# One shared count of PSUM banks for up and down projections, and gated tiles of 352, 352 and 360 columns

### Which function is being tuned?

```python
def split_proj(x, w_in):
    p = jnp.einsum('ntd,de->nte', x, w_in)
    q, k, v, a, g = jnp.split(p, [D_ATTN, 2 * D_ATTN, 3 * D_ATTN, 3 * D_ATTN + D_CONV], axis=-1)
    ...
    return heads(q), heads(k), heads(v), a * jax.nn.sigmoid(g)      # the last is u, 1024 channels

def block_out(x, o_attn, c, w_out, ln1_g, ln1_b, w_up, w_down, ln2_g, ln2_b):
    mixed = jnp.concatenate([o_attn.astype(x.dtype).reshape(n, t, D_ATTN), c], axis=-1)
    z = jnp.einsum('nte,ed->ntd', mixed, w_out)
    h = layer_norm(DN_ALPHA * x + z, ln1_g, ln1_b)
    f = jnp.einsum('ntf,fd->ntd', jnp.square(jax.nn.relu(jnp.einsum('ntd,df->ntf', h, w_up))), w_down)
    return layer_norm(DN_ALPHA * h + f, ln2_g, ln2_b)
```

### What does the change do?

In `back_banks`, the up products (`Ux`, two banks) and the down tiles (`dn`, one bank) had counts of their own: `u`, in pairs of banks, for the up products, and `j`, shared with the other single-bank tiles, for the down tiles. Now one count `u`, in banks, serves both: an up product advances it by 2, a down tile by 1, and each takes the bank or pair at which it stands. In the front stage the three tiles of the gated part start at columns 0, 352 and 704 and have 352, 352 and 360 columns; the ScalarE buffers of the sigmoid grow to 360 columns.

```diff
-XT3 = [(0, 355), (355, 355), (710, 354)]
+XT3 = [(0, 352), (352, 352), (704, 360)]
@@ back_banks
         elif s[0] == "Ux":
-            bank[s] = (2 * (u % 4), 2)
+            bank[s] = (u % 8, 2)
+            u += 2
+        elif s[0] == "dn":
+            bank[s] = (u % 8, 1)
             u += 1
-        elif s[0] == "dn":
-            bank[s] = (j % 8, 1)
-            j += 1
     return bank
@@ _build
-    sig = [at("sig%d" % i, TMP + i * 1440, [128, 355], F32) for i in range(3)]
+    sig = [at("sig%d" % i, TMP + i * 1440, [128, 360], F32) for i in range(3)]
```

### What does the profiler show before the change?

How to read it: one execution, slowest core, us unless ns; L and a number is a source line. 1 busy time by engine, 2 the same in 40 slices (tenths; PEclk the granted TensorE clock), 3 DMA queues, 4 the chain that set the end, 5 groups by cost and what they waited for, 6 DMA issues and landing times.

```text
span 1601.1 us, 32268 instructions; the slowest of 8 cores (1595.1 to 1601.1 us)
## 1 busy us (share of the span) xinstructions
PE 1510.8 (94%) x12216; PEld 1128.9 (71%) x12216; DVE 945.7 (59%) x1334; ACT 520.6 (33%) x1064; POOL 330.7 (21%) x310
## 2 busy tenths in 40 slices
PE   3899999999979899989999999999999999999986
PEld 1466556888647677778778687686786876865775
DVE  0499999899736535873445444454454444442774
ACT  0011222332667622464114032050240320402566
POOL 2010000000012033422042051240420512301342
PEclk9999999999979999999999999999999999999998
DMA  9786785356499871735435644646447443494122
GB/s 130 120 138 107 146 158 119 94 115 116 71 142 158 163 154 49 136 76 120 82 69 101 122 76 94 121 85 115 87 97 125 77 90 70 107 169 78 51 81 85
DMA packets 80758, 171.73 MB, mean 107 GB/s; under 512 B 25520, under 2 KB 59728, under 8 KB 71392
## 3 DMA queue, kind: packets, MB, share of 16 engines
q0 software_dynamic: 38288, 114.53, 43.3%
q1 hardware_dynamic: 42320, 55.15, 14.4%
HBM read 260.80 MB, written 40.19 MB: 188 GB/s over the span
## 4 chain that ended last, share of the span: by engine, by line
PE 81%; DMA 8%; ACT 4%; DVE 3%; issue 3%; POOL 1%; DVEq 0%; ACTq 0%; POOLq 0%; SPq 0%
PE psum L1412 24%; PE psum L694 23%; PE psum L1332 12%; PE psum L1331 12%; PE psum L1339 5%; DMA slots<-winP 3%; DMA vc<-cvP 3%; DMA xr<-xTP 1%; DVE acc L1625 1%; DMA v<-vscr 1%; ACT cB L889 1%; DVE acc L1718 1%; DVE acc L1598 1%; PE psum L786 1%; ACT acc L1569 1%
## 5 line engine op out<-in xcount | busy, mean ns | idle before, releaser
L1412 PE MATMUL psum<-hid,raw 128*128 128x344 bf16 x2688 | 393.3, 309 | 1.6 <-ACT hid L1540 1.6
L1412 PEld LDWEIGHTS psum<-hid,raw 128*128 128x128 bf16 x2688 | 262.9, 98 | 130.3 <-issue 1.9
L1024 DVE SCALAR_TENSOR_TENSOR cacc<-u_ext,pch_s,cacc 128x1062 f32<-128x1062 bf16 x210 | 264.6, 1321 | 1.0
L694 PE MATMUL psum<-xo_s,slots 128*128 128x344 bf16 (+2 forms) x1440 | 216.7, 313 | 5.1 <-DMA slots<-winP 5.1
L1711 DVE TENSOR_TENSOR acc<-psum,acc 128x344 f32<-128x344 f32 x240 | 124.0, 517 | 153.0 <-PE psum L1412 153.0
L694 PEld LDWEIGHTS psum<-xo_s,slots 128*128 128x128 bf16 x1440 | 141.3, 98 | 80.2 <-issue 5.9
L1529 ACT COPY tmp<-psum 128x516 f32<-128x516 f32 x72 | 42.1, 584 | 376.5 <-PE psum L1332 376.5
L1241 POOL TENSOR_TENSOR ln_Q<-ln_Q,tmp 128x172 f32<-128x172 f32 (+5 forms) x105 | 93.6, 896 | 169.8 <-ACT tmp L1563 89.0
L1279 POOL TENSOR_TENSOR raw<-raw 128x2048 bf16<-128x2048 bf16 x24 | 97.7, 4072 | 141.9 <-DVE X L1655 141.9
L542 POOL DMA_DIRECT2D slots<-winP x38 | 20.3, 546 | 386.3 <-PE psum L694 351.9
L1535 ACT ACTIVATE tmp<-tmp 128x516 f32<-128x516 f32 x96 | 60.5, 630 | 93.6 <-DVE tmp L1681 60.9
(11 more groups left out here) (201 smaller groups left out, 2696.7 us busy)
## 6 DMA issues: line engine op xcount, KB each, us to landing
raw<-wupP POOLq DMA_DIRECT2D x32, 1024.0 KB, 9.2
raw<-wdnP POOLq DMA_DIRECT2D x28, 1024.0 KB, 8.9
slots<-winP POOLq DMA_DIRECT2D x38, 512.0 KB, 11.2
wo<-woutP POOLq DMA_DIRECT2D x16, 512.0 KB, 20.1
ks<-ck SPq DMA_DIRECT2D x8, 1020.0 KB, 10.9
vs<-cv SPq DMA_DIRECT2D x8, 1020.0 KB, 16.2
xo_s<-xo POOLq DMA_DIRECT2D x8, 532.0 KB, 25.4
koutT<-kst SPq DMA_DIRECT2D x24, 172.0 KB, 4.8
```

The source lines that it names most:

```text
L694: mm = pe.h.matmul(out, l, r, start=(i == 0), stop=(i == n - 1))
L1024: dve.h.scalar_tensor_tensor(out=o, in0=i_, scalar=pch[:, ch, j:j + 1], in1=o, op0=ALU.mult, op1=ALU.add).then_inc(*M.up("tap", ch, j))
L1412: mm = pe.h.matmul(ps(b, n), w[:, (1, 0, 3, 2)[2 * h2 + f2], j % 2, p, :], hid[(4 * blk + p) % 5][:, f2, t0:t0 + n], start=(k == 0), stop= ...
```

### How long did it take before?

| what | before |
|---|---|
| time, median of 3 runs (lowest to highest) | 1602.73 us (1601.19 to 1828.46) |
| profiled execution, its own time | 1602.36 us |
| its span, slowest of 8 cores | 1601.1 us |
| spans of the 8 cores | 1595.1 to 1601.1 us |
| mean granted TensorE clock, die 0 and die 1 | 0.986 and 0.986 |
| TensorE matmul busy | 1510.8 us (94%) |
| VectorE busy | 945.7 us (59%) |
| ScalarE busy | 520.6 us (33%) |
| GpSimd busy | 330.7 us (21%) |
| share of the chain of waits: TensorE, DMA, ScalarE, VectorE | 81%, 8%, 4%, 3% |

### Faster or slower?

New time over old: 0.9951, so close to no change.

| what | before | after |
|---|---|---|
| time, median of 9 runs each, taken together | 1604.45 us | 1596.45 us |
| ratio, 95% interval | | 0.9951 [0.9937, 0.9964] |
| profiled execution, span of its slowest core | 1601.1 us | 1592.9 us |
| TensorE matmul busy | 1510.8 us | 1510.2 us |
| ring of up and down steps, first down tile to the first tile behind the ring | 683.50 us | 677.11 us |

The kernel is about half a per cent faster, some 8 us. The medians are over all runs; in some of these the cores of a die ran slower at a lower clock, and the ratio and its interval leave those out. Most of the gain is in one stage. L1331 and L1332 are the two matmuls of each term of an up product, L1412 is the matmul of a down tile, and `hid` is what the up steps leave for the down steps.

What follows compares the result with a forecast made beforehand. The prediction took both changed places to be bound by TensorE; about 1602 us less 5.4 (bank waits) and 2 (new tiles) gave 1595 us. It gave no range, only a slower case near 1640 us and nothing of the size of 2%.

Steps and rivals of the forecast that it cites:

- take off 5.4 us: Feed-forward stage: the six TensorE waits of up steps' first products for VectorE's accumulation of a down tile vanish, 5.4 us.
- nothing swallows it: Feed-forward stage: TensorE sets the end and no DMA wait shows that could swallow the 5.4 us.
- into the down steps the order is as good: Seam from up to down steps: first down tiles take banks of M5 and M3, products freed before the last, M6.
- way to slower: Down tiles on banks VectorE combines late: about 1 us at each of 24 up and 28 down steps, near 1640 us; given little.
- the new tiles bring 2 us, perhaps 4: Front stage, gated part: 672 matmuls take 103.3 instead of 105.3 us, as odd or unaligned tiles seemed to cost a few nanoseconds.

### Why was the prediction right, and where a term was off?

**The main cause.** The gain comes from TensorE no longer waiting, at six places in the feed-forward ring, for VectorE to read the PSUM bank that it wants next (PSUM is the memory that TensorE writes its products to, here used as eight banks). Before, a block of 48 down tiles and four up steps of 28 pairs of banks both made whole turns of the eight banks, so the first up product behind each block always got the pair with the last down tile's bank. The trace showed 5.4 us of waits there. With one count the product gets the pair of the eighth- and seventh-last tiles, and the waits are gone. The ring fell from 683.50 to 677.11 us. With the one count alone, and the old tiles, the kernel took 0.9956 of its time before [0.9940, 0.9972], with the ring again at 677.11 us. The full change took 0.9951 [0.9937, 0.9964].

The Trainium skill, "Perfetto Trace Analysis", section "Optimizing Tensor Performance", says that independent matmul groups should rotate through different PSUM banks so that emptying one overlaps the matmuls of the next. By that rule, the trace agrees, with one addition: both old counts did rotate, and these six waits, 5.4 us, came only where the two rotations met.

**The step "take off 5.4 us" was right, and a little low.** The ring shortened by 6.39 us. The idle rows count from the modelled end of the last matmul. A matmul of 344 columns lasts 309 ns but takes 146 ns in the stream, so each break also costs the part of the last one that nothing overlaps: 0.309 - 0.146 = 0.16 us, some 1.0 us for the six. The busy time fell by just that, from 676.48 to 675.52 us for the same 5266 matmuls. On average a wait at such a seam is thus worth 1.06 us here, where the rows say 0.9 us (5.4 us over six).

**The step "nothing swallows it" was right.** From the last tile of the ring to the end it was 151.35 us before and after. TensorE sets the pace of the ring: after the change it is busy 675.52 of 677.11 us, at a granted clock of 1.00, and the one wait left is not for a DMA.

**The step "into the down steps the order is as good" was right, and it was where the danger lay.** With two counts, but the up products two pairs later, the first down tile of a block met the bank that VectorE combines last. TensorE then waited 8.4 us in six waits, and the kernel took 1.0021 [1.0006, 1.0036] of its time before. The prediction's way to slower, about a microsecond at every one of the 24 up and 28 down steps and an end near 1640 us, was priced far too high for this collision: it comes once per block of down steps but the last, 1.3 to 1.5 us each time, and the kernel took 1608.79 us. With the up products one pair later, the ring took 677.11 us and the kernel 0.9949 [0.9928, 0.9970] of its time before. So it isn't the one count as such that helps: both assignments tried that hand out long-free banks at both kinds of seam (the second of them at every seam but the last) gave the same ring.

**The step "the new tiles bring 2 us, perhaps 4" was wrong.** With the new tiles alone the kernel took 1.0004 [0.9989, 1.0019] of its time before. The prediction had read a mean of 320 ns for tiles of 355 columns against 313 ns for 354 as a cost of odd or unaligned tiles. That mean mixed two clocks. Right behind a weight wait of 5.1 us, TensorE ran some 4 us at the 1.2 GHz level (granted clock 0.55 and 0.60 from 52 to 56 us), and all matmuls of that stretch are of the 355 form. From 60 to 165 us, at full clock, 355 columns take 315 ns and 354 take 313. The new tiles of 352 columns showed 321 ns over the whole front and 313 ns at full clock: the high mean stayed with the place in time and not with the width. At full clock, the busy time of the 672 matmuls goes, as an estimate from the busy time per matmul in that stretch, from 448 x 154.0 + 224 x 154.9 ns = 103.7 us to 448 x 151.8 + 224 x 157.6 ns = 103.3 us. The term is thus about 0.4 us, a fifth of what was forecast, and too small for the timed runs to show.

The Trainium skill, "TensorE: Matmul & The Clock Gate", section "Single matmul latency", gives (398 + N) / 2.4 ns for one matmul of N columns at full clock: an estimate from it is 313.8 ns for 355 and 313.3 ns for 354. The rows at full clock agree within 1.3 ns (315 and 313); a mean of 320 ns already stood outside it.

**The total held because the two errors are small and opposed, and in part by luck.** The forecast was 5.4 + 2 us, 1595 us. Measured were about 8 us in the timed runs (1596.45 us) and 8.2 us between the two profiles, of which 6.39 us are the ring. The other 1.8 us of the profiles lie ahead of the ring, which began at 766.25 us before and 764.44 us after. They can't be put down to the change: the full change and the kernel with the new tiles alone do the same work in the same banks up to the ring, and it began at 764.44 us in the one profile and at 769.53 us in the other, a spread of 5.1 us, with different lengths of the waits for DMA and of the low-clock stretch. Whether a part of the timed 8 us beyond 6.4 is real stays open; 6.4 us is a ratio of 0.9960, inside the interval of the full change. The 1.6 us that the tiles did not bring are about as large as this open rest, which is why the sum came out so close.

### What carries over to other kernels?

Where two kinds of work take PSUM banks from counts of their own, look at the seams: if both make whole turns in a block, the same pair of banks meets at every seam, and one wait per block shows as a small, regular line in the waits of TensorE. Give each step a bank that has long been free, at both seams, by one count or by an offset; a bad offset can cost more (here 8.4 us of waits) than the collision that it removes (5.4 us). Before a mean duration of a group is read as a cost of its shape, read the same group in a stretch at one granted clock.

### What did the runs show of the hardware that was not expected?

TensorE restarted later at one seam than at the other, counted from the end of the VectorE instruction that freed its bank: 0.14 to 0.15 us at the first product of an up step (six waits in the kernel before), 0.47 to 0.65 us at the first tile of a block of down steps (six waits with the up products two pairs later). In program order the down tile has its waits for the weight and for `hid` behind the wait for the bank, and the up product has its waits for the data ahead of it; that these waits, then taken one by one, make up the difference is only argued and wasn't tried.

The low clock behind the same weight wait of 5 to 6 us did not last equally long: in the kernel before it was over by 56 us (granted clock 1.00 from 56 to 58 us), in the profile after it lasted until about 58 us (0.53 from 56 to 58 us), with 8 instead of 15 matmuls in these 2 us. Why it differs stays open.
